# Moving two V blocks and the last key norms to head 12, and weighing the second half of the decode's value pages on TensorE

## The diff under test

Value blocks 7 and 8 of the last group and the sums of squares of the last pair of keys become jobs of head 12; ScalarE squares those keys between jobs instead of after them. GpSimd and VectorE no longer weigh the second half's pages. A new job, `dec_pages`, at the end of head 14, multiplies each page block (128x128) by the two columns of weights of its heads and sums the pages in PSUM; VectorE copies the result out, and `dec_out` 1 multiplies only the new row. Each result row of `dec_pages` has a column for both heads of its pair, of which the right one is read. The last value store on GpSimd's queue goes from head 11 to head 12.

```diff
-    11: value_jobs(3, 5, 6) + norm_jobs(6) + value_jobs(3, 6, NBLK),
-    12: key_jobs(7) + [("dec_decay",)],
-    13: norm_jobs(7) + out_jobs(0) + [("dec_max",)] + out_jobs(1) + [("dec_shift",)] + out_jobs(2),
-    14: [("dec_own",), ("dec_den",)] + out_jobs(3, 4),
+    11: value_jobs(3, 5, 6) + norm_jobs(6) + value_jobs(3, 6, 7),
+    12: key_jobs(7) + value_jobs(3, 7, NBLK) + norm_jobs(7) + [("dec_decay",)],
+    13: out_jobs(0) + [("dec_max",)] + out_jobs(1) + [("dec_shift",)] + out_jobs(2),
+    14: [("dec_own",), ("dec_den",)] + out_jobs(3, 4) + [("dec_pages",)],
...
             if STREAM[i] == ("W", RAW - 1):
-                sp.wait_ge(s["job"], JOB[("K", PAIRS - 1, len(CHUNKS) - 1)] + 1)
+                sp.wait_ge(s["job"], JOB[("V", GROUPS - 1, NBLK - 1)] + 1)
...
-            if n in (3, 7, 11):
+            if n in (3, 7):
                 values_out(n // 4 + 1)
...
             if n == 12:
                 for page in range(PAGES):
                     gather(3 * PAGES + page)
-            if n == 13:
-                pool.wait_ge(s["dec_e"], 1)
-                weigh_pages(pool, b, s, 1, POOL_PAGES, s["weighed"], s["page_sum"], (PAGES, PAGES - 1))
+                values_out(3)
...
+            if n == 2 * PAIRS - 4:
+                square_keys(PAIRS - 1)
             for job in later[2:]:
                 empty(job)
...
+            elif kind == "dec_pages":
+                dve.tensor_copy(b["dec_o"][:, :], bank[:, 0:H_FOX]).then_inc(done, 1)
...
-                        dve.tensor_tensor(out[at], cols[at], factor[at, :, h], ALU.mult).then_inc(s["o_pages"], 1)
+                        dve.tensor_tensor(out[at], pages[at, :, h], factor[at, :, h], ALU.mult).then_inc(s["o_pages"], 1)
                     dve.wait_ge(s["o_pages"], 2)
-                    last = dve.tensor_tensor(out, out, bank[:, SB_PAIRS:2 * SB_PAIRS], ALU.add)
+                    last = dve.tensor_tensor(out, out, cols, ALU.add)
...
-            if n == 14:
-                weigh_pages(dve, b, s, 1, DVE_PAGES, s["weighed_dve"], s["page_sum_dve"], (0, 0))
...
+            elif kind == "dec_pages":
+
+                pe.wait_ge(s["dec_e"], 1)
+                for page in range(PAGES):
+                    slot, count = unit_arrived(("v", 1, page))
+                    pe.wait_ge(s["cache_in"][slot], count)
+                    for a in range(SB_PAIRS):
+                        last = pe.matmul(bank[:, 2 * a:2 * a + 2], cache_slot(b, slot)[:, a * P:(a + 1) * P],
+                                         b["dec_t"][:, page, 2 * a:2 * a + 2], start=(page == 0 and a == 0),
+                                         stop=(page == PAGES - 1), skip_group_check=True)
```

More of the change, by code:

```diff
@@ L213 @@
 KEY_PAGES_AT = {1: (0, [0, 1]), 2: (0, [2, 3]), 3: (0, [4]), 4: (0, [5]), 5: (0, [6, 7]), 10: (1, [0, 1]), 11: (1, [2, 3, 4]), 12: (1, [5, 6, 7])}
-POOL_PAGES, DVE_PAGES = range(0, 6), range(6, PAGES)
 def unit_slot(u):
@@ L234, in cache_slot, with weigh_pages @@
     return b["a"][:, (slot - CACHE) * (D // 2):(slot - CACHE + 1) * (D // 2)]
[L237 to L243, removed]
+def weigh_pages(eng, b, s):
+    weights = b["dec_s"][:, 0]
+    first = cache_slot(b, 0)
+    for i, page in enumerate(range(PAGES)):
+        slot, count = unit_arrived(("v", 0, page))
         x = cache_slot(b, slot)
@@ L247, in weigh_pages @@
         eng.tensor_tensor(x3, x3, weights[:, page, :].unsqueeze(2).broadcast_to([P, H_FOX, HD]), ALU.mult
-                          ).then_inc(weighed, 1)
-        eng.wait_ge(weighed, before[0] + i + 1)
+                          ).then_inc(s["weighed"], 1)
+        eng.wait_ge(s["weighed"], i + 1)
         if i:
             if i > 1:
-                eng.wait_ge(page_sum, before[1] + i - 1)
-            eng.tensor_tensor(first, first, x, ALU.add).then_inc(page_sum, 1)
+                eng.wait_ge(s["page_sum"], i - 1)
+            eng.tensor_tensor(first, first, x, ALU.add).then_inc(s["page_sum"], 1)
 def f(ap):
@@ L321, in attention_phase @@
         dec_own=m.buf("dec_own", SB_PAIRS), dec_mx=m.buf("dec_mx", H_FOX), dec_m8=m.buf("dec_m8", 1),
-        dec_f=m.buf("dec_f", 2, H_FOX), dec_m=m.buf("dec_m", 2, H_FOX), after=m.buf("after", 2, PAGES, H_FOX), dec_den=m.buf("dec_den", 3, H_FOX), new_w=m.buf("new_w", H_FOX))
+        dec_f=m.buf("dec_f", 2, H_FOX), dec_m=m.buf("dec_m", 2, H_FOX), after=m.buf("after", 2, PAGES, H_FOX), dec_den=m.buf("dec_den", 3, H_FOX), dec_o=m.buf("dec_o", H_FOX), new_w=m.buf("new_w", H_FOX))
     b |= dict(o_sq=b["q"][:, 0:SB_PAIRS, :], on=b["q"][:, 0:SB_PAIRS, :])
@@ L329, in attention_phase @@
              "qs_hi qs_lo own_in front_v front_moved decay_zero ramp masks o_sq2 o_part o_root on "
-             "rows cache_prod after dec_k weighed page_sum weighed_dve page_sum_dve own_value dec_exp dec_cap dec_log "
+             "rows cache_prod after dec_k weighed page_sum own_value dec_exp dec_cap dec_log "
              "dec_sp dec_w own_prod dec_mx dec_e dec_part dec_m dec_f dec_fe o_pages dec_scaled dec_rden new_w").split()
@@ L538, in _ @@
                 pool.wait_ge(s["dec_w"], 1)
-                weigh_pages(pool, b, s, 0, range(PAGES), s["weighed"], s["page_sum"], (0, 0))
+                weigh_pages(pool, b, s)
             if n == 9:
@@ L630, in keys_high, with square_keys @@
             act.activation(b["ks"][at, h, :], b["k"][at, 0:TP], ACT.Copy).then_inc(s["ks_hi"], 1)
+        def square_keys(p):
+            act.wait_ge(s["dve_empty"], emptied(("K", p, 2)))
+            if p > SB_PAIRS:
+                act.wait_ge(s["k_done"], p - SB_PAIRS)
+            act.activation(b["norm"][:, 0:T], b["k"][:, :], ACT.Square).then_inc(s["k_sq"], 1)
         def queries_ready(p):
@@ L775, in _ @@
                                ).then_inc(s["q_sq"], 1)
[L776 to L780, removed]
+            if n % 2 == 0 and SB_PAIRS <= p + 1 < PAIRS - 1:
+                square_keys(p + 1)
             if n == 13:
@@ L905, in empty @@
                     dve.wait_ge(s["dec_rden"], 1)
+                    dve.wait_ge(s["dve_empty"], emptied(("dec_pages",)))
                     factor = b["dec_f"][:, 0].rearrange("p (a h) -> p a h", h=2)
+                    pages = b["dec_o"][:, :].rearrange("p (a h) -> p a h", h=2)
                     for h in range(2):
                         at = slice(h * HD, (h + 1) * HD)
-                        dve.tensor_tensor(out[at], cols[at], factor[at, :, h], ALU.mult).then_inc(s["o_pages"], 1)
+                        dve.tensor_tensor(out[at], pages[at, :, h], factor[at, :, h], ALU.mult).then_inc(s["o_pages"], 1)
                     dve.wait_ge(s["o_pages"], 2)
-                    last = dve.tensor_tensor(out, out, bank[:, SB_PAIRS:2 * SB_PAIRS], ALU.add)
+                    last = dve.tensor_tensor(out, out, cols, ALU.add)
                     last.then_inc(done, 1)
@@ L1239, in run @@
                 half = job[1]
[L1240 to L1244, removed]
-                for a in range(SB_PAIRS):
[L1246 to L1252, removed]
+                pe.wait_ge(s["own_value"] if half else s["page_sum"], 1 if half else PAGES - 1)
+                sums = flat(own_value(b))[0:META + 1] if half else cache_slot(b, 0)
+                for a in range(SB_PAIRS):
+                    last = pe.matmul(bank[:, a:a + 1], sums[:, a * P:(a + 1) * P], b["ones"][0:META + 1 if half else P, 0:1],
+                                     start=(a == 0), stop=True, skip_group_check=True)
+            elif kind == "dec_pages":
[7 more added lines that the diff above has]
+                                         stop=(page == PAGES - 1), skip_group_check=True)
             last.then_inc(s["job"], 1)
```

## The computation

```python
# prompt, FoX heads
k_fx = rms_norm(heads(k_fx, H_FOX), k_g)
p = softmax(where(mask, q @ k.T / sqrt(64) + C[t] - C[s], NEG))
o = p @ v
# decode token, FoX heads: 8 pages of 128 cached rows, and the new row
p = softmax(q . k_all / sqrt(64) + decay)          # 1,024 cached keys + 1
o_fx = sum over rows of p[row, head] * v_all[row, head, :]
# then
x = x + merge(o_sb, o_fx) @ w_out ; x = x + squared_relu(rms_norm(x) @ w_up) @ w_down
```

## Baseline

| What | Value |
|---|---|
| median of 3 runs | 505.5 us |
| profiled execution, its own time | 505.18 us |
| its span on the slowest core (core 2) | 503.4 us |
| spans of the 8 cores | 480.3 to 503.4 us |
| TensorE busy | 481.6 us (96%) |
| VectorE / ScalarE / GpSimd busy | 235.8 / 168.1 / 91.5 us |
| granted TensorE clock, cores 0 to 3 | 0.965, 0.968, 0.921, 0.918 |
| granted TensorE clock, cores 4 to 7 | 0.962, 0.962, 0.954, 0.952 |

### One profiled run, no edit

How to read it: one execution, slowest core, us unless ns; L and a number is a source line. 1 busy time by engine, 2 the same in 40 slices (tenths; PEclk the granted TensorE clock), 3 DMA queues, 4 the chain that set the end, 5 groups by cost and what they waited for, 6 DMA issues and landing times. The chain is left out here.

```text
span 503.4 us, 8278 instructions; the slowest of 8 cores (480.3 to 503.4 us)
## 1 busy us (share of the span) xinstructions
PE 481.6 (96%) x3488; PEld 449.6 (89%) x3488; DVE 235.8 (47%) x389; ACT 168.1 (33%) x309; POOL 91.5 (18%) x96
## 2 busy tenths in 40 slices
PE   5999999899999999999999999789999999999997
PEld 5897999898988989888999897569899999999997
DVE  3992585844764853847435854882421111000000
ACT  4837444521633644732622714401411111000000
POOL 2027300002000230259160051650000000000000
PEclk9899999999999999999999999966788888888888
DMA  7944674105233450432250289415977888787400
GB/s 206 313 142 105 173 169 139 62 11 113 79 105 105 127 146 1 117 98 83 85 153 17 84 192 228 169 43 158 326 207 249 244 246 249 246 251 250 112 5 12
DMA packets 22117, 73.23 MB, mean 145 GB/s; under 512 B 3476, under 2 KB 4504, under 8 KB 22080
## 3 DMA queue, kind: packets, MB, share of 16 engines
q1 hardware_dynamic: 16864, 55.71, 36.7%
q0 software_dynamic: 5216, 16.99, 13.0%
HBM read 63.60 MB, written 9.09 MB: 144 GB/s over the span
## 5 line engine op out<-in xcount | busy, mean ns | idle before, releaser
L1132 PE MATMUL ps<-sb_w_hi,sb_h_hi 128*128 128x256 f32 (+3 forms) x288 | 83.3, 289 | 7.1 <-DVE sb_w_lo L822 4.2
L1133 PE MATMUL ps<-sb_w_lo,sb_h_hi 128*128 128x256 f32 (+3 forms) x288 | 81.7, 284 | 0.0
L1134 PE MATMUL ps<-sb_w_hi,sb_h_lo 128*128 128x256 f32 (+3 forms) x288 | 81.6, 283 | 0.0
L1499 PE MATMUL ps<-sb_h,sb_late 128*128 128x129 f32 x512 | 68.4, 307 | 0.0
L1516 PE MATMUL ps<-sb_u,sb_late 128*128 128x129 f32 x512 | 68.4, 308 | 0.0
L1516 PEld LDWEIGHTS ps<-sb_u,sb_late 128*128 128x128 f32 x512 | 68.4, 223 | 0.0
L1499 PEld LDWEIGHTS ps<-sb_h,sb_late 128*128 128x128 f32 x512 | 68.3, 222 | 0.0
L1132 PE MATMUL ps<-sb_h_hi,sb_w_hi 128*128 128x348 f32 (+1 forms) x192 | 62.4, 325 | 0.0
L1133 PE MATMUL ps<-sb_h_lo,sb_w_hi 128*128 128x348 f32 (+1 forms) x192 | 61.9, 322 | 0.0
L1132 PEld LDWEIGHTS ps<-sb_w_hi,sb_h_hi 128*128 128x128 f32 (+1 forms) x288 | 51.9, 180 | 11.1 <-issue 5.2
L1134 PE MATMUL ps<-sb_h_hi,sb_w_lo 128*128 128x348 f32 (+1 forms) x192 | 61.7, 322 | 0.0
(11 more groups left out here) (238 smaller groups left out, 717.5 us busy)
## 6 DMA issues: line engine op xcount, KB each, us to landing
sb_late<-w_late SPq DMA_DIRECT2D x64, 512.0 KB, 4.8
sb_raw<-w_first SPq DMA_DIRECT2D x22, 512.0 KB, 6.9
k_out<-sb_k POOLq DMA_DIRECT2D x8, 520.5 KB, 5.7
v_out<-sb_v POOLq DMA_DIRECT2D x4, 1024.0 KB, 6.3
sb_raw<-w_late SPq DMA_DIRECT2D x8, 512.0 KB, 3.9
sb_raw<-x_all SPq DMA_DIRECT2D x4, 521.0 KB, 8.5
sb_v<-x_all SPq DMA_DIRECT2D x4, 521.0 KB, 13.4
sb_cache<-w_v SPq DMA_DIRECT2D x2, 528.0 KB, 9.6
```

Of the source, the lines that this page charges most:

```text
L1132: pe.matmul(out, hi[0], hi[1], start=start, stop=False, skip_group_check=True)
L1133: pe.matmul(out, hi[0], lo[1], start=False, stop=False, skip_group_check=True)
L1134: return pe.matmul(out, lo[0], hi[1], start=False, stop=stop, skip_group_check=True)
L1499: last = pe.matmul(ps[:, j % 4, 0:NQ], tile(j)[:, k * P:(k + 1) * P], h2[:, k, :], start=(k == 0), stop=(k == KT - 1))
```

## Measured

Run time went up by 1.4%.

The changed kernel takes 516.6 us in the median of 20 runs, and the kernel before 511.0 us in 20 runs beside it. The ratio of the two is 1.0137, with a 95% interval of 1.0072 to 1.0203: slower by 1.4%. Single executions of either kernel spread by 10 us and more, as other cores get a lower TensorE clock in the MLP each time; the ratio leaves disturbed executions out, which the medians don't.

What follows compares the result with a forecast made beforehand. TensorE was taken to bound the stretch from head 11 to the MLP. 505.5 us + 2 for the move + 5.5 for the decode (8 to 9 less 3) - 3 for a sooner recovering clock = 510 us, range 501 to 517.

Steps and rivals of the forecast that it cites:

- Head 11 gives up 2.6 us of the 5.5 us moved: Head 11: two V blocks of 5.5 us leave, but waits for keys and a VectorE copy limit the gain to 2.6 us.
- The move loses 2 us in all: Heads 11 to 13: head 12 pays 5.5 us and about 2 us of norms; after gains, about 2 us lost.
- 28 products more, part of them at full clock, for 8 to 9 us: Decode on TensorE: 32 products gained, four lost; 7 us at full clock, 14 us at half, taken as 8 to 9 us.
- Narrow products will hardly raise the clock: Decode products: the clock is 0.50 where they go; they hardly raise it, but part should run at full clock.
- 3 us of waits in heads 13 and 14 come back: Decode: TensorE regains the 2.14 us wait for the turned copy and about 1 us of smaller waits; 3 us subtracted.
- A sooner recovering clock gives 3 us: TensorE's clock recovers somewhat sooner in the denser stream; 3 us subtracted from the sum.
- The strongest way to the other side: Filled gaps of heads 13 and 14 keep the clock up through 20 us at half: 10 us back, ending at 500 us.
- the forecast's slowest core: The core the prediction named as slowest: core 2.

Runs made afterwards that it cites:

- the move alone: Kernel before with the two V blocks, norms, square and value store moved, pages still weighed by GpSimd and VectorE: 509.06 us against 503.57 us.
- the pages alone: Kernel before with the second half's value pages multiplied by TensorE and the jobs in their old places: 511.22 us against 503.57 us.

## Looking back

### Why the prediction had the direction and missed the size

The forecast was 510 us from 505.5 us, slower by 0.9%. Measured was 1.4% slower (ratio 1.0137, interval 1.0072 to 1.0203; medians 516.6 and 511.0 us). The main cause is that both halves of the change cost time on TensorE, the engine that sets the end, and two sizes in the sum were too small: the move was put at 2 us and cost 5 us, and the decode's products were put at 8 to 9 us and took 13.75 us. With the move alone the kernel took 509.1 us against 503.6 us, and the four cores of the earlier die ended 5.4 us later than before (486.6 us against 481.3 us, medians of all runs). The 32 products stood for weighing that had mostly run beside TensorE's work, and gave back less than they took: with the pages alone the kernel took 511.2 us against 503.6 us (those four cores 5.1 us later), and with 28 of the 32 products left out of the changed kernel 505.9 us (those four cores 2.1 us earlier than before).

- **Head 11 gives up 2.6 us of the 5.5 us moved.** Right: it went from 18.7 to 16.1 us on core 2 (18.6 to 16.4 us on core 1). The waits came where they were forecast, 1.52 us for the keys' low half and 1.19 us for the turned copy.
- **The move loses 2 us in all.** This step failed in its size: with the move alone heads 11 to 13 took 55.1 us against 50.1 us, a loss of 5 us. Head 12 was to pay 5.5 us of V blocks and 2 us of norms, and paid 9.6 us. The largest missing term is 1.61 us of waiting for ScalarE's square of the keys, which stood in its queue behind the emptying of V block 8 although ScalarE had been idle for 13 us. With the square ahead of the V blocks that wait was gone, and head 12 took 25.3 us instead of 26.9 us. Head 13 gave 2 us back with the move alone; the sum needed 2.9 us.
- **28 products more, part of them at full clock, for 8 to 9 us.** This step failed too, by two errors that partly cancel. The last sum lost eight products and not four, as it had two partial sums and now multiplies only the new row; so it was 24 more. And on core 2, as on three others, none of the 32 ran at full clock: they took 0.43 us each, 13.75 us in all. On the other four cores part did, and the 32 took 10.4 to 11.2 us. With four of them left, on a core whose clock stood at full there, they took 0.25 us each, so the half clock made up about 6 of the 13.75 us. The columns streamed don't set this price: an O job's products of 129 columns take 0.26 us each at full clock. What both have in common is the load of 128x128 weights, twice per product by the trace's count (64 loads for 32 products); that it sets the price is worked out from this, not tested. The Trainium skill, "TensorE: Matmul & The Clock Gate", section "LDWEIGHTS (loading the stationary operand)", puts a load's time on its columns, at columns / 1.2 ns; two loads of 128 columns are 213 ns by that, an estimate. The trace's 250 ns at full clock lie near it, and its 430 ns at half clock at twice that.
- **Narrow products will hardly raise the clock.** Right, and stronger than it was priced. The clock stood at 0.50 for 10 to 20 us, by core, with TensorE busy without a gap, and on four cores it fell only some 3 us into the products. With 8 products of 512 columns in their place (the picking out of their sums left out) it was back at full within 4 us, the products took 7.6 us, and head 14 took 17.2 us instead of 25.6 us.
- **3 us of waits in heads 13 and 14 come back.** Right in kind: the 2.14 us for the turned copy are gone in head 14, and with the pages alone head 13 took 13.2 us instead of 14.1 us. VectorE's chain for the decode's denominator, 5.3 us beside GpSimd's weighing, took 2.0 us without it.
- **A sooner recovering clock gives 3 us.** The reason was wrong and the size came out by luck: the clock recovered later, and stood at half for 20.3 us in one stretch through head 14 (core 2), where before it had two stretches of 6.8 and 6.5 us there. It rose only for head 15, where before it was mostly at half. That head went from 13.8 to 6.7 us: 3.6 us from the last sum (4.6 to 1.0 us, eight products fewer and full clock), 2.1 us from the O jobs and 1.3 us from the values, both at full clock.
- **Nothing was forecast for the way into the MLP.** It cost 2.5 us. With head 15 that short, SyncE was still issuing ten weight loads, 5.9 us of them, when the last head was done, and the barrier waited. With all of these loads issued 38 us ahead of the heads' end, the MLP began 0.3 us behind the last copy, as before the change, and the part behind the last head took 125.8 to 128.1 us instead of 130 us.
- **The strongest way to the other side**, a denser stream that keeps the clock up through heads 13 and 14, did not come: on core 2 the clock fell at 332 us, 2 us before the products, and stayed down until 352 us.

On single early cores these terms add up to 12 us (206.6 to 218.2 us behind head 10, core 1), above the 7 us that the ratio says and its interval's upper end of 10 us. The slowest core is picked by which cores run their MLP at 0.81 of the clock or come late to head 10, and that mixes into the end. In the profiled execution before, the end was set by core 2 (503.4 us), early but with 149.6 us behind its last copy; the latest core with full clock in its MLP ended at 498.1 us. After, it was set by core 5 (514.1 us), which came to the end of head 10 only at 295.7 us and ran its MLP at full clock; this core had ended at 495.5 us before. So the forecast's slowest core was not the one that set the end after the change. How much of the ratio the slow MLP before hides was not separated.

### What to carry to other kernels

Work that an idle engine does beside the limiting one costs little (here some 3 us of waits); moved to the limiting engine it costs its full price, and that price is to be taken at the clock of the place where it goes. Here matmuls with 2 moving columns cost as much as those with 129, and kept TensorE at half clock; let the small operand be the stationary one, if the result's layout allows it, as 8 products of 512 columns took 7.6 us where 32 of 2 took 13.75 us. When jobs are moved between stages, walk through the in-order queues of the helping engines too: a square behind two evacuations cost 1.6 us, and a queue of loads behind the last job 2.5 us, and both waits went away with another order alone.

### What the runs showed of the hardware that was not expected

- A fully busy TensorE can stay at half clock: 4.00 us busy out of 4.00 us at a clock of 0.50, three windows in a row, with two-column products; and on four cores the clock fell from full to half some 3 us into such products.
- Small VectorE operations of 128x8 elements (products of two operands in SBUF) took about 1.0 us while GpSimd's tensor operations of 1.0 to 1.6 us ran beside them, and 0.17 us without; a reciprocal of 128x8 among them took 0.20 us in both kernels. The Trainium skill, "GPSIMD Engine Reference", section "Specifications", says that GpSimd's SBUF interfaces are shared with VectorE, with contention for VectorE instructions in a 2-port mode or with two SBUF inputs; the trace fits that.
- In the MLP some cores ran at a clock of 0.81 where others of the same die stayed at 1.00: before, core 2 took 149.6 us behind head 15 and core 1 127.8 us. In every profiled execution, before or after, the cores of one die also come to the end of head 10 by 7 to 28 us later than those of the other; between 30 and 80 us into the span their clock stood at half for 7 to 20 us in all, and that of the earlier cores for at most 5 us. No experiment looked into either.
